# Expert gates: eight tokens' keys in one VectorE comparison, the weights multiplied in by GpSimd

### What does this kernel compute?

```python
experts = e1 * N_KEYS + e2
g = jax.nn.softmax(cs, axis=-1).astype(x.dtype)
...
def chunk_fn(args):
    xt, et, gt = args
    act = jax.nn.gelu(jnp.einsum('td,tkd->tk', xt, u_tab[et])) * gt
    return jnp.einsum('tk,tkd->td', act, v_tab[et])
```

### What was edited?

VectorE compares the first keys of eight tokens with the key numbers in one operation (`match1`) and the second keys of eight tokens in another (`one2`). GpSimd multiplies `match1` by the weights into `one1`, four tokens to an operation. The turned keys and weights and the three sets of rows lie in tensors of their own, in the place of `w_parts` and `a_parts`, which are used later. GpSimd's staging copies are gone.

```diff
+        with nc.sbuf_tensor("one_hots", [P, 3 * 16 * P], F32) as one_hots:
+            with nc.sbuf_tensor("picks", [P, 3 * L], F32) as picks:
+                pass
...
+        first_key, second_key, gate_of = (picks[:, n * L:(n + 1) * L] for n in range(3))
+        one1, one2, match1 = (one_hots[:, n * 2048:(n + 1) * 2048].rearrange("p (j e) -> p j e", j=16) for n in range(3))
...
                 for g in range(4):
-                    pe.wait_ge(oh1, at(4 * g + 4, 16))
+                    pe.wait_ge(oh1, at(g + 1, 4))
                     pe.wait_ge(oh2, at(g // 2 + 1, 2))
-                    if g % 2:
-                        pe.wait_ge(oh2_pool, at(g // 2 + 1, 2))
...
             def rows(i=None):
-                def col(v, j, n=1):
-                    return v[:, j:j + n] if i is None else v[:, bass.ds(i * 16 + j, n)]
+                def same(o, keys, g):
+                    e = keys[:, 8 * g:8 * g + 8] if i is None else keys[:, bass.ds(i * 16 + 8 * g, 8)]
+                    return tt_(o[:, 8 * g:8 * g + 8, :], e.unsqueeze(2).broadcast_to([P, 8, P]),
+                               iota.unsqueeze(1).broadcast_to([P, 8, P]), ALU.is_equal)
                 for g in range(2):
                     if i is not None:
+                        dve.wait_ge(oh1, i * 4 + (2 * g - 2))
+                    same(match1, first_key, g).then_inc(matched, 1)
+                    if i is not None:
                         dve.wait_ge(gate_psum, i * 4 + (2 * g - 2))
-                    tt_(one2[:, 8 * g:8 * g + OWN2, :], col(e2, 8 * g, OWN2).unsqueeze(2).broadcast_to([P, OWN2, P]),
-                        iota.unsqueeze(1).broadcast_to([P, OWN2, P]), ALU.is_equal).then_inc(oh2, 1)
-                    for j in range(8 * g, 8 * g + 8):
-                        ts(one1[:, j, :], iota, col(e1, j), col(gt, j), ALU.is_equal, ALU.mult).then_inc(oh1, 1)
+                    same(one2, second_key, g).then_inc(oh2, 1)
...
-            def second_rows(g):
-                for j in range(8 - OWN2):
-                    last = pool.tensor_scalar(one2[:, 8 * g + OWN2 + j], iota, staged[:, g, j:j + 1], None, ALU.is_equal)
-                last.then_inc(oh2_pool, 1)
...
+            def weigh(i=None):
+                for g in range(2):
+                    pool.wait_ge(matched, g + 1 if i is None else i * 2 + (g + 1))
+                    if i is not None:
+                        pool.wait_ge(gate_psum, i * 4 + (2 * g - 2))
+                    for h in range(2):
+                        j = 8 * g + 4 * h
+                        w = gate_of[:, j:j + 4] if i is None else gate_of[:, bass.ds(i * 16 + j, 4)]
+                        pool.tensor_tensor(one1[:, j:j + 4, :], match1[:, j:j + 4, :],
+                                           w.unsqueeze(2).broadcast_to([P, 4, P]), ALU.mult).then_inc(oh1, 1)
```

More of the change, by code:

```diff
@@ L49 @@
 LOWEST = -3.0e38
-OWN2 = 4
 CONDW = 42
@@ L139 @@
 KEYT0 = 36864
-E1T0, E2T0, GT0 = 38912, 39168, 39424
-OH10 = 36864
-OH20 = 40448
 Y0 = 0
@@ L325, in build @@
         oh2 = sem("second_one_hot_ready")
-        e2_staged = sem("second_keys_staged")
         gate_psum = sem("expert_gates_summed")
@@ L330, in build @@
         seeded = sem("residual_in_sum")
-        oh2_pool = sem("second_one_hot_of_gpsimd")
+        matched = sem("first_keys_matched")
         n2_split = sem("expert_input_split")
@@ L892, in _ @@
             mm.then_inc(seeded, 1)
-            one1, one2 = view(OH10, 16, P), view(OH20, 16, P)
             def gate_tokens(i=None):
@@ L1241, in _ @@
             act.activation(g, g, ACT.Exp).then_inc(cs_exp, 1)
-            for n, at in enumerate((E1T0, E2T0, GT0)):
+            for n, turned in enumerate((first_key, second_key, gate_of)):
                 act.wait_ge(picks_t, n + 1)
-                act.activation(view(at, L), bank[4 + n][:, 0:L], ACT.Copy).then_inc(picks_copied, 1)
+                act.activation(turned, bank[4 + n][:, 0:L], ACT.Copy).then_inc(picks_copied, 1)
             gates = view(0, KEYS, L)
@@ L1735, in _ @@
             dve.wait_ge(seeded, 1)
-            one1, one2 = view(OH10, 16, P), view(OH20, 16, P)
-            e1, e2, gt = view(E1T0, L), view(E2T0, L), view(GT0, L)
             def rows(i=None):
-                def col(v, j, n=1):
-                    return v[:, j:j + n] if i is None else v[:, bass.ds(i * 16 + j, n)]
+                def same(o, keys, g):
+                    e = keys[:, 8 * g:8 * g + 8] if i is None else keys[:, bass.ds(i * 16 + 8 * g, 8)]
+                    return tt_(o[:, 8 * g:8 * g + 8, :], e.unsqueeze(2).broadcast_to([P, 8, P]),
+                               iota.unsqueeze(1).broadcast_to([P, 8, P]), ALU.is_equal)
                 for g in range(2):
                     if i is not None:
+                        dve.wait_ge(oh1, i * 4 + (2 * g - 2))
+                    same(match1, first_key, g).then_inc(matched, 1)
+                    if i is not None:
                         dve.wait_ge(gate_psum, i * 4 + (2 * g - 2))
-                    tt_(one2[:, 8 * g:8 * g + OWN2, :], col(e2, 8 * g, OWN2).unsqueeze(2).broadcast_to([P, OWN2, P]),
-                        iota.unsqueeze(1).broadcast_to([P, OWN2, P]), ALU.is_equal).then_inc(oh2, 1)
-                    for j in range(8 * g, 8 * g + 8):
-                        ts(one1[:, j, :], iota, col(e1, j), col(gt, j), ALU.is_equal, ALU.mult).then_inc(oh1, 1)
+                    same(one2, second_key, g).then_inc(oh2, 1)
             rows()
@@ L1859, in _ @@
             pool.wait_ge(seeded, 1)
[L1860 to L1866, removed]
-            def second_rows(g):
-                for j in range(8 - OWN2):
-                    last = pool.tensor_scalar(one2[:, 8 * g + OWN2 + j], iota, staged[:, g, j:j + 1], None, ALU.is_equal)
-                last.then_inc(oh2_pool, 1)
[L1873 to L1879, removed]
-            with pool.Fori(1, L // 16) as i:
[L1881 to L1886, removed]
+            def weigh(i=None):
[8 more added lines that the diff above has]
+                                           w.unsqueeze(2).broadcast_to([P, 4, P]), ALU.mult).then_inc(oh1, 1)
+            weigh()
+            with pool.Fori(1, L // 16) as i:
+                weigh(i)
             pool.wait_ge(ea_ready, KEYS)
```

### What does the profiler show before the change?

One profiled execution on the slowest core, in us unless ns is written; L12 is line 12 of the kernel. 1 busy time (PEld: TensorE's weight loads), 2 busy tenths in 40 slices (PEclk: granted clock), 3 DMA queues, 4 the chain that ended last, 5 costly groups with the idle time before them and its releaser, 6 DMA issues.

```text
span 2585.9 us, 35560 instructions
## 1 busy us (share of the span) xinstructions
PE 2343.2 (91%) x12626; PEld 1893.9 (73%) x12626; DVE 1416.5 (55%) x2635; ACT 853.7 (33%) x1225; POOL 242.0 (9%) x263
## 2 busy tenths in 40 slices
PE   5899989999989999999899979616799999999998
PEld 1655458887867657999686757615699999999997
DVE  2545154442267453664256422988766666666665
ACT  2333132222233332443133211105544444444443
POOL 0034000000030142000000000009500000000000
PEclk7999999999999999999898989859999999999999
DMA  7136223222242243555442313200155555555553
GB/s 270 66 119 223 95 85 97 97 97 90 90 126 89 88 149 131 172 185 173 147 133 98 116 54 132 98 0 0 65 185 188 185 188 184 189 186 187 185 188 122
DMA packets 92828, 340.98 MB, mean 132 GB/s; under 512 B 10409, under 2 KB 10436, under 8 KB 92368
## 3 DMA queue, kind: packets, MB, share of 16 engines
q1 hardware_dynamic: 89280, 325.10, 37.7%
q0 software_dynamic: 3472, 14.87, 1.9%
HBM read 338.88 MB, written 1.05 MB: 131 GB/s over the span
## 4 chain that ended last, share of the span: by engine, by line
PE 81%; DVE 10%; POOL 3%; ACT 2%; issue 1%; DMA 1%; POOLq 0%; DVEq 0%; SPq 0%; ACTq 0%
PE bank L699 21%; PE bank L929 14%; PE bank L941 14%; PE bank L488 11%; PE bank L726 7%; POOL tail_zone L1870 3%; PE bank L527 3%; PE bank L653 3%; PE bank L670 2%; DVE main_zone L1301 2%; DVE main_zone L1304 2%; PE bank L660 1%; PE bank L802 1%; PE bank L554 1%; DMA weight_ring<-in_stream 1%
## 5 line engine op out<-in xcount | busy, mean ns | idle before, releaser
L699 PE MATMUL bank<-act_parts,first_w_parts 128*128 128x512 f32 (+1 forms) x2928 | 577.3, 358 | 33.6 <-DVE act_parts L1301 33.3
L699 PEld LDWEIGHTS bank<-act_parts,first_w_parts 128*128 128x128 f32 x2928 | 482.1, 191 | 124.6 <-issue 36.0
L929 PEld LDWEIGHTS bank<-n_parts,w_parts 128*128 128x128 f32 x3072 | 387.0, 192 | 13.7 <-issue 3.9
L929 PE MATMUL bank<-n_parts,w_parts 128*128 128x256 f32 x3072 | 390.3, 284 | 3.7 <-DVE w_parts L1304 3.7
L1304 DVE TENSOR_TENSOR w_parts<-weight_ring,w_parts 128x1024 fp32r<-128x1024 f32 x256 | 312.3, 1221 | 118.4 <-ACT w_parts L1068 118.4
L488 PE MATMUL bank<-main_zone,weight_ring 128*128 128x272 f32 (+2 forms) x1472 | 364.9, 408 | 12.7 <-DVE main_zone L1301 10.0
L1304 DVE TENSOR_TENSOR first_w_parts<-weight_ring,first_w_parts 128x1024 fp32r<-128x1024 f32 x166 | 207.2, 1251 | 304.1 <-ACT first_w_parts L1068 303.9
L941 PE MATMUL bank<-w_parts,a_parts 128*128 128x512 f32 x1536 | 372.6, 391 | 0.5 <-DVE w_parts L1304 0.5
L488 PEld LDWEIGHTS bank<-main_zone,weight_ring 128*128 128x128 f32 x1472 | 281.3, 192 | 90.5 <-issue 43.4
L1068 ACT ACTIVATE w_parts<-weight_ring 128x1024 fp32r<-128x1024 f32 x256 | 269.9, 1055 | 191.7 <-PE bank L929 191.3
L941 PEld LDWEIGHTS bank<-w_parts,a_parts 128*128 128x128 f32 x1536 | 280.3, 188 | 54.0 <-issue 1.1
(11 more groups left out here) (196 smaller groups left out, 1930.6 us busy)
## 6 DMA issues: line engine op xcount, KB each, us to landing
weight_ring<-in_stream SPq DMA_DIRECT2D x618, 512.0 KB, 3.3
main_zone<-in_rel_bias POOLq DMA_DIRECT2D x6, 512.0 KB, 9.7
main_zone<-in_decay POOLq DMA_DIRECT2D x1, 1536.0 KB, 9.0
main_zone<-in_xT POOLq DMA_DIRECT2D x1, 1024.0 KB, 11.3
main_zone<-in_ctxT POOLq DMA_DIRECT2D x1, 1024.0 KB, 15.9
main_zone<-in_mask_even POOLq DMA_DIRECT2D x1, 1024.0 KB, 21.1
tail_zone<-in_rel_bias POOLq DMA_DIRECT2D x2, 512.0 KB, 16.5
tail_zone<-in_keysT POOLq DMA_DIRECT2D x1, 1024.0 KB, 5.4
```

Source lines behind the costliest of these rows:

```text
L699: mm = pe.matmul(o[:, 0:w], wb[:, hw, k, :], fin[:, hx, k, 0:w], start=(k == 0 and n == 0), stop=(k == DC - 1 and n == 2))
L929: mm = pe.matmul(bank[e % 3][:, 0:L], w[:, hw, k, :], n2p[:, hx, k, :], start=(k == 0 and n == 0), stop=(k == DC - 1 and n == 2))
```

### How long did it take before?

| | |
|---|---|
| time, median of 3 | 2590.74 us (2588.4 to 2597.06) |
| profiled execution | 2587.67 us, span 2585.9 us |
| TensorE busy | 2343.2 us (91%) |
| VectorE busy | 1416.5 us (55%) |
| ScalarE busy | 853.7 us (33%) |
| GpSimd busy | 242.0 us (9%) |
| share of the chain that ended last: TensorE, VectorE, GpSimd | 81%, 10%, 3% |

### Faster or slower?

The edit cost 0.81% of the run time.

The kernel takes 2612.44 us (median of 4 runs, 2610.59 to 2614.53) against 2590.12 us before in the same comparison: ratio 1.0081, 95% interval 1.0068 to 1.0093. It is 22.3 us slower, where 53 us were forecast. The profiled execution has a span of 2608.8 us.

A forecast was written before the change was run, and what follows sets the result against it. Expert-gate rounds were to be bound by VectorE and GpSimd in turn: 2.44 + 2.4 us plus handing over, 4.95 against 3.29 us, times 32 adds 53 us. Forecast 2644 us, 8 in 10 between 2606 and 2670 us.

The forecast's parts named there:

- The main cause: Expert gates: GpSimd gets almost nothing done while VectorE reads two inputs, so their times add up to 4.95 us a round.
- the path: Expert gates: all 53 us added over 32 rounds delay the kernel, since the dense stage waits for the whole table.
- GpSimd's term of the sum: Expert gates: two 128x512 multiplies a round, estimated by size at 1.2 us each, 2.4 us a round.
- handing over: Expert gates: a little time a round beyond 4.84 us of VectorE's and GpSimd's work, giving say 4.95 us.
- VectorE's term: Expert gates: two 128x1024 two-input comparisons a round at 1.22 us each, 2.44 us.
- The rival: Expert gates: multiply partly overlaps VectorE, round about 2.7 us, kernel 2572 us; faster by over 0.3% had chance 0.16.

### Why was the prediction right in its direction and wrong in its size?

**The main cause, right.** The change makes the kernel 22.3 us slower because VectorE's comparisons, with both operands in SBUF (the memory in which the kernel keeps its tensors), and GpSimd's multiplies exclude one another. In the changed kernel the comparison takes 2.06 us and the multiply 2.02 us, and a round of eight tokens 3.95 us, against 3.29 us before. With VectorE's second operand read from PSUM (the banks that TensorE writes) instead, which makes its data meaningless and leaves the program otherwise the same, they took 1.21 and 1.04 us, the round 2.26 us, and the kernel 2557.5 us against 2612.4 us. That run also shows that VectorE's being busy is not what hurts, but its second operand from SBUF. The Trainium skill, page "SBUF — State Buffer", section "Who interferes with whom", says that a VectorE instruction with two SBUF inputs contends with a GpSimd instruction that reads SBUF, and one with at most one such input, outside the two-port modes, does not. The traces agree: 2.06 us with two SBUF inputs and 1.21 us with one.

**The clue was in the trace of before.** There one VectorE operation with two inputs (0.69 us a round) stretched a pair of GpSimd's comparisons from 1.03 to 1.64 us. The prediction read this as exclusion and carried it over to a stage with nothing but such operations. That was right, and so was the path: the stage's own rounds account for 21 of the 22.3 us.

**The step that failed: GpSimd's term of the sum.** The prediction added 2.44 us of comparisons, 2.4 us of multiplies and 0.11 us for handing over, 4.95 us a round, and so 53 us. Measured are 3.95 us. GpSimd's 1.2 us for a 128x512 multiply came by size from a 128x2048 operation of 4.80 us. With VectorE's work cut to almost nothing the multiply came every 1.00 us. And of that, only 0.85 us adds to VectorE's time (a comparison every 1.98 us, less the 1.13 us that it needs undisturbed); the other 0.15 us overlap. So the term is 2 x 0.85 = 1.70 us, not 2.4 us. With the multiply cut to half its size a comparison came every 1.55 us, which gives 0.42 us for the half: the term is proportional to the size. Why the larger operation costs more for its size is not shown; two others of 128x2048 in the kernel before took 4.60 us, which would still give 1.15 us.

**VectorE's term, somewhat too large.** 1.22 us was the duration of one operation. Undisturbed comparisons start every 1.13 us, since the recorded times of neighbours overlap; two make 2.26 us, not 2.44 us. The trace of before had this difference: the operation of 0.69 us at 1777.21 us was followed 0.61 us later by this one, and 0.61 us is also what GpSimd lost.

```profile
1777.82 2.31 DVE L1298 TENSOR_SCALAR tail_zone<-small_zone,tail_zone 128x128 f32<-128x128 f32 x8
```

No time for handing over shows: with the multiply cut to four elements a comparison came every 1.14 us, 0.01 us more than undisturbed. The three differences, 0.70, 0.18 and 0.11 us, are 0.99 us a round, or 32 us of the 53 us forecast.

**VectorE loses as well, which the prediction did not have.** It had VectorE run ahead until it waits for weighed rows, and GpSimd work only then. In fact the two take turns, one operation each, and VectorE's records are stretched from 1.21 to 2.06 us. For the sum this makes no difference, but it changes how the profile looks: a VectorE that seems 100% busy. The trace of before showed this loss at the very operation from which the prediction sized GpSimd's multiply (start us, us, then what):

```profile
760.70 4.80 POOL L1838 TENSOR_TENSOR tail_zone<-tail_zone 128x2048 f32<-128x2048 f32 x1
760.95 5.63 DVE L1304 TENSOR_TENSOR first_w_parts<-weight_ring,first_w_parts 128x1024 fp32r<-128x1024 f32 x1
```

A two-input VectorE operation, of a kind that takes 1.22 us by itself, started 0.25 us after GpSimd's multiply, took 5.63 us and ended 1.08 us after it.

**The rival, wrong in its time.** It said that the multiply needs the contested access for only a part of its time, and so a round takes 2.7 us. An overlap there is, but of 0.15 us in each multiply, and a round takes 3.95 us. The two ran fully side by side when VectorE's second operand came from PSUM: 2.26 us a round.

### What carries over to other kernels?

Before work is split between VectorE and GpSimd, count VectorE's operations with two SBUF operands: here their time and that of GpSimd's multiplies added up (1.13 + 0.85 = 1.98 us a pair), so a fair split on paper was no split. One operand in PSUM removed it (1.13 us a pair); whether this kernel could spare a bank for the true list of key numbers was not tried. Size such operations from start to start, and from rows of their own size.

### What did the runs show of the hardware that was not expected?

Waiting for the other engine is recorded as busy time, not as idle: with its comparison cut to 128x8, VectorE took 746 ns for it beside a working GpSimd, and with its multiply cut to 128x4, GpSimd took 1104 ns beside a working VectorE.

Of the 1.00 us from one of GpSimd's multiplies to the next, only 0.85 us adds to VectorE's time. The Trainium skill, page "SBUF — State Buffer", section "SBUF: two separate sides", says that whichever of the two starts first gets the shared pair of ports for the whole instruction. The measurement is somewhat shorter, in the kernel before as well: there VectorE's operation ended 1.08 us after GpSimd's multiply of 4.80 us, 0.14 us less than the 1.22 us that it takes alone. Both fit a fixed part of about 0.15 us of GpSimd's operation (an estimate from 1.00 - 0.85 us) that runs beside VectorE; no run tested this.

TensorE's granted clock fell in this stage of the changed kernel. The same stretch of the changed kernel, of the one with the halved multiply and of the kernel before, in this order (window, length, busy us and count of PE, PEld, DVE, ACT, POOL, clock, DMA share, GB/s):

```profile
1780.00:1800.00 20.00, 14.01 (x80) 11.83 (x80) 20.00 (x12) 10.60 (x10) 20.00 (x11) 0.84 0.00 0
```

```profile
1780.00:1800.00 20.00, 14.72 (x104) 12.29 (x103) 20.00 (x14) 14.01 (x14) 20.00 (x14) 1.00 0.00 0
```

```profile
1780.00:1800.00 20.00, 12.48 (x100) 11.44 (x100) 17.62 (x55) 11.61 (x12) 18.60 (x32) 1.00 0.00 0
```

It is 0.84 of full speed in the first and 1.00 in the others: a mean between the levels of 1.2 and 2.4 GHz. Before it fell, TensorE worked for 1.15 us at a time and waited 0.66 to 1.00 us for rows. Pauses alone do not explain it, since the kernel before waited 1.23 to 1.26 us between stretches of about 2 us and kept its clock; the cause stays open. The rounds are no longer for it, since VectorE and GpSimd, which set them, work without a gap (20.00 of 20 us each).
